# Squares of most norms on GpSimd, and a reordered start of the first FFN

**Profile.** The page is one execution under the profiler, slowest core; times in us unless marked ns, Lnnn a source line. Parts: engine busy times, 40 slices in busy tenths (PEclk is TensorE's granted clock), DMA queues, the critical chain, the costliest instruction groups (busy, mean ns, idle before and its releaser), DMA issues.

```text
span 3201.2 us, 47894 instructions; the slowest of 8 cores (3196.2 to 3201.2 us)
## 1 busy us (share of the span) xinstructions
PE 2748.9 (86%) x15656; PEld 1336.3 (42%) x15656; DVE 1667.9 (52%) x3263; ACT 912.7 (29%) x1845; POOL 341.8 (11%) x354
## 2 busy tenths in 40 slices
PE   1589999969995899999878999996577568999997
PEld 0245544434442455454333444442233334444443
DVE  1354444457885444444655454444666764455446
ACT  2421111252125411111454111125555654111114
POOL 1000000000000000000011000001556540000000
PEclk9799999989997999999988999997688889999998
DMA  9333123212522344222202353430200022122203
GB/s 203 72 53 51 30 40 53 40 29 46 85 40 51 67 66 71 38 51 34 47 7 40 66 86 67 73 60 7 47 3 8 8 40 40 21 35 45 40 1 113
DMA packets 39247, 158.07 MB, mean 49 GB/s; under 512 B 3616, under 2 KB 7328, under 8 KB 29344
## 3 DMA queue, kind: packets, MB, share of 16 engines
q0 software_dynamic: 24336, 127.12, 23.8%
q1 hardware_dynamic: 14672, 27.88, 3.0%
HBM read 272.52 MB, written 13.51 MB: 89 GB/s over the span
## 4 chain that ended last, share of the span: by engine, by line
PE 72%; DVE 10%; issue 7%; ACT 7%; DMA 2%; POOL 2%; DVEq 1%; ACTq 0%; SPq 0%; POOLq 0%
PE bk L683 49%; PE bk L718 18%; DVE TMPA L990 2%; DVE X L936 2%; PE bk L752 2%; DMA X<-xin 2%; ACT adar L903 1%; ACT Hb L893 1%; DVE STAT L1142 1%; PE bk L735 1%; ACT sq L881 1%; PE bk L812 1%; DVE TMPA L1122 1%; POOL TMPA L1212 1%; ACT L886 1%
## 5 line engine op out<-in xcount | busy, mean ns | idle before, releaser
L683 PE MATMUL bk<-Hb,ring 128*128 128x512 bf16 (+2 forms) x8720 | 1814.5, 361 | 41.6 <-DVE TMPA L1122 11.8
L683 PEld LDWEIGHTS bk<-Hb,ring 128*128 128x128 bf16 x8720 | 824.7, 99 | 918.2 <-issue 129.4
L1020 DVE TENSOR_TENSOR ab<-sg,bk 128x512 bf16<-128x512 f32 (+2 forms) x440 | 273.1, 621 | 1031.0 <-PE bk L683 950.7
L718 PE MATMUL bk<-ab,ring 128*128 128x512 bf16 (+2 forms) x3520 | 755.3, 353 | 39.2 <-DVE X L936 24.8
L867 ACT ACTIVATE sg<-bk 128x512 f32<-128x512 f32 (+2 forms) x440 | 239.2, 544 | 1588.1 <-PE bk L683 1587.8
L936 DVE SCALAR_TENSOR_TENSOR X<-bk,Gb,X 128x512 f32<-128x512 f32 x768 | 568.2, 749 | 98.6 <-PE bk L718 46.5
L718 PEld LDWEIGHTS bk<-ab,ring 128*128 128x128 bf16 x3520 | 328.5, 98 | 389.2 <-issue 63.9
L752 PE MATMUL bk<-sq,ONES 128*128 128x512 bf16 (+2 forms) x280 | 108.4, 399 | 221.3 <-ACT sq L881 220.6
L893 ACT ACTIVATE Hb<-TMPA,MODALL,Ab 128x512 bf16<-128x512 f32 (+1 forms) x256 | 188.8, 769 | 174.7 <-DVE TMPA L990 166.4
L1203 POOL DMA_DIRECT2D adar<-wada x72 | 38.1, 530 | 1494.2 <-PE bk L683 1446.7
L881 ACT ACTIVATE sq<-X 128x512 bf16<-128x512 f32 (+2 forms) x280 | 155.3, 576 | 127.9 <-PE bk L752 87.3
(11 more groups left out here) (104 smaller groups left out, 1221.6 us busy)
## 6 DMA issues: line engine op xcount, KB each, us to landing
ring<-wffn POOLq DMA_DIRECT2D x60, 1024.0 KB, 16.7
adar<-wada POOLq DMA_DIRECT2D x74, 512.0 KB, 5.3
X<-xin SPq DMA_DIRECT2D x4, 2048.0 KB, 35.9
ring<-wconv POOLq DMA_DIRECT2D x8, 1024.0 KB, 14.1
y<-X SPq DMA_DIRECT2D x8, 1024.0 KB, 4.3
ring<-wffn POOLq DMA_DIRECT2D x12, 512.0 KB, 10.6
ring<-wada POOLq DMA_DIRECT2D x6, 512.0 KB, 16.8
adar<-rope SPq DMA_DIRECT2D x4, 512.0 KB, 4.0
```

Of the source, the lines that this page charges most:

```text
L683: ins = e.matmul(out, w(kk), mv(kk), start=kk == 0, stop=kk == 7)
L718: ins = e.matmul(b[:, :t.n], Wd[:, f, u.i * 128:(u.i + 1) * 128], AB[u.ab % 2][:, f, :t.n], start=f == 0, stop=f == F - 1)
L1020: e.tensor_tensor(out=AB[u.ab % 2][:, u.i, :t.n], in0=SG[u.sg % 2][:, :t.n], in1=bank("U", u.U)[:, :t.n], op=ALU.mult).then_inc(u_read, 1)
```

**Timings so far.**

| what | value |
|---|---|
| time, median of 3 runs | 3205.47 us (3204.97 to 3205.7) |
| the profiled execution's own time | 3202.78 us |
| its span (slowest core, 7) | 3201.2 us |
| spans of the 8 cores | 3196.2 to 3201.2 us |
| mean granted TensorE clock, core 7 | 0.937 of full speed |
| TensorE matmul busy | 2748.9 us (86%) |
| VectorE busy | 1667.9 us (52%) |
| ScalarE busy | 912.7 us (29%) |
| GpSimd busy | 341.8 us (11%) |
| chain that ended last, by engine | PE 72%, DVE 10%, issue 7%, ACT 7%, DMA 2% |

**Task.**

```python
def _rmsnorm(x, g):
    x32 = x.astype(jnp.float32)
    y = x32 * lax.rsqrt(jnp.mean(x32 * x32, axis=-1, keepdims=True) + EPS)
    return (y * g.astype(jnp.float32)).astype(x.dtype)

def _modulate(h, shift, scale):
    return h * (1 + scale[:, None, :]) + shift[:, None, :]

def _adaln(c, w, b, n):                       # the modulation: w is 1024 x 9216 in each layer
    mod = jax.nn.silu(c) @ w + b
    return jnp.split(mod, n, axis=-1)

def _swiglu(h, wg, wu, wd):
    return (jax.nn.silu(h @ wg) * (h @ wu)) @ wd

# in each layer: FFN, then convolution (layer 0) or window attention (layer 1), then FFN;
# each of the three (and the shared K/V, and the output) has a norm of its own in front
h = _modulate(_rmsnorm(x, p['norm_g'][layer, 0]), sh1, sc1)
x = x + 0.5 * g1[:, None, :] * _swiglu(h, p['w_ffn_gate'][layer, 0], ...)
```

**Change tried.** Squares of the norms in front of the first FFN (tiles 2 to 4), the convolution, the second FFN, the shared K/V, the attention go to GpSimd, 184 of 280; they signal a semaphore of their own. Tile 1 of x is loaded when tile 0 has come, tile 2 when the first weights too have come, then tiles 3 and 4 one behind the other. The first eight `ada` units and tile 0's `hh` and `hs` stand in front of tile 1's squares and sums. The next four `ada` units, and the load of the second part's weights, stand behind tile 1's gate and up, and the steps of the first part are woven by hand.

```diff
@@ -111,6 +111,8 @@
         out = []
         for j in range(8):
             out.append(Unit("sq", t, j, norm=nm))
+
+            out[-1].pool = nm.sub not in ((1, 2), "final") and (nm.sub != (0, 0) or t.ti > 1)
             if j:
                 out.append(Unit("nm", t, j - 1, norm=nm))
         return out + [Unit("nm", t, 7, norm=nm)]
@@ -179,21 +181,22 @@
 
 
     order.append(Unit("load", part=f00[0]))
-    order.extend(squares(norms[0, 0], T0[0]) + [Unit("rs", T0[0], norm=norms[0, 0])])
-    order.extend(squares(norms[0, 0], T0[1]) + [Unit("rs", T0[1], norm=norms[0, 0])])
+
+    g = [ffn_step(f00[0], t) for t in T0]
+    S = [squares(norms[0, 0], t) for t in T0]
+    RH = [to_h(norms[0, 0], t) for t in T0]
+    order.extend(S[0] + RH[0][0])
     order.extend(ada_of[0, 0][:8] + [Unit("aload", k=8), Unit("aload", k=9), Unit("md", norm=norms[0, 0])])
-    order.extend(to_h(norms[0, 0], T0[0])[1])
-    order.append(Unit("load", part=f00[1]))
-    at(0, [], to_h(norms[0, 0], T0[1])[1] + squares(norms[0, 0], T0[2]))
-    for a, k in ((1, 2), (2, 3), (3, 4)):
-        r, h = to_h(norms[0, 0], T0[k])
-        at(a, r, h + (squares(norms[0, 0], T0[k + 1]) if k < 4 else []))
+    order.extend(RH[0][1] + S[1] + RH[1][0])
     queue += ada_of[0, 0][8:] + ada_of[0, 1]
-
-    def rate00(c):
-        return 4 if c == 0 else (1 if c >= 5 and c % 2 == 1 else 0)
-
-    normal(f00, ffn_step, (0, 1), rate00)
+    order.extend(weave(g[0][0], RH[1][1]))
+    order.extend(weave(g[1][0], S[2]) + [Unit("load", part=f00[1])] + adas(4))
+    order.extend(weave(g[0][1], RH[2][0] + RH[2][1]))
+    order.extend(weave(weave(g[2][0], g[1][1]), S[3] + RH[3][0] + RH[3][1]))
+    order.extend(weave(weave(g[3][0], g[2][1]), S[4] + RH[4][0] + RH[4][1]))
+    order.extend(weave(g[4][0], g[3][1]))
+    prev = g[4][1]
+    normal(f00[1:], ffn_step, (0, 1), lambda c: 1 if c % 2 == 0 else 0)
     queue += ada_of[0, 2]
     normal(cv, conv_step, (0, 2), lambda c: 1 if len(queue) else 0)
     order.append(Unit("cso"))
@@ -406,7 +409,7 @@
         ring_in = [sem("ring_in%d" % i) for i in range(2)]
         ada_in = [sem("ada_in%d" % i) for i in range(2)]
         head_in = [sem("head_in%d" % i) for i in range(6)]
-        sq_full, sq_used, rs_full = sem("sq_full"), sem("sq_used"), sem("rs_full")
+        sq_full, sqp_full, sq_used, rs_full = sem("sq_full"), sem("sqp_full"), sem("sq_used"), sem("rs_full")
         tmp_full, h_done, hs_done = sem("tmp_full"), sem("h_done"), sem("hs_done")
         dve_step, xs_done, tap_done = sem("dve_step"), sem("xs_done"), sem("tap_done")
         rope_in = [sem("rope_in%d" % i) for i in range(2)]
@@ -482,6 +485,7 @@
         tmp_free, sg_free, rs_of, rs_free, sums_no = {}, {}, {}, {}, {}
         h_now, h_read, x_now, ada_d = {}, {}, {}, {}
         z_end, z_no = {}, {}
+        sq_of, n_sq_by = {}, [0, 0]
         ab_md, mod_md = {}, {}
         qt_u = {0: 0, 1: 0}
         kv_tbl, q_tbl = {}, {}
@@ -554,6 +558,8 @@
                     sums_no[u.norm.no, ti] = n_sq // 8
                 u.no = n_sq
                 n_sq += 1
+                n_sq_by[u.pool] += 1
+                sq_of[u.no] = (sqp_full if u.pool else sq_full, n_sq_by[u.pool])
                 u.x = x_now[ti, u.i]
             if u.kind == "nm":
                 u.N = sums_no[u.norm.no, ti]
@@ -748,7 +754,7 @@
                 elif kind == "nm":
                     if u.i == 0 and u.N >= 1:
                         e.wait_ge(n_read, u.N)
-                    e.wait_ge(sq_full, u.no + 1)
+                    e.wait_ge(*sq_of[u.no])
                     e.matmul(bank("N", 0)[:, :t.n], ONES[:, :], SQ[u.no % 2][:, :t.n], start=u.i == 0, stop=u.i == 7).then_inc(sq_used, 1)
                 elif kind == "kk":
                     Wk, _ = kv_w(u.part)
@@ -874,7 +880,7 @@
                         j = 2 * u.part["p"] + u.i
                         e.wait_ge(u_read, u.U + 1)
                         e.activation(out=CVB[u.i][:, :t.n], in_=UB[u.i][u.z % 2][:, 0:t.n], func=AF.Identity, scale=VEC[:, CW + j:CW + j + 1]).then_inc(tap_done, 1)
-                elif kind == "sq":
+                elif kind == "sq" and not u.pool:
                     e.wait_ge(*u.x)
                     if u.no >= 2:
                         e.wait_ge(sq_used, u.no - 1)
@@ -1201,6 +1207,12 @@
                     if u.k - 2 in TABLES:
                         e.wait_ge(k_done, kk_last.no)
                     e.dma_start(out=ada_w(u.k), in_=wada_d[u.k].rearrange("p (k f) -> p k f", k=8)).then_inc(ada_in[u.k % 2], 16)
+                elif kind == "sq" and u.pool:
+                    e.wait_ge(*u.x)
+                    if u.no >= 2:
+                        e.wait_ge(sq_used, u.no - 1)
+                    xs = X[:, u.i, t.c0:t.c0 + t.n]
+                    e.tensor_tensor(out=SQ[u.no % 2][:, :t.n], in0=xs, in1=xs, op=ALU.mult).then_inc(sqp_full, 1)
                 elif kind in ("kk", "qq"):
                     t1, t2 = TMP[u.tmp % 3][:, :t.n], TMP[(u.tmp + 1) % 3][:, :t.n]
                     if kind == "kk":
@@ -1256,12 +1268,16 @@
 
             e.dma_start(out=VEC[:, 0:NV], in_=vec_d).then_inc(vec_in, 16)
             e.dma_start(out=TMP[0][:, 0:136].rearrange("p (j s) -> p j s", j=8), in_=cin).then_inc(c_in, 16)
-            for t in T0[:2]:
-                x_load(t)
-
+
+            x_load(T0[0])
+            e.wait_ge(x_in[0], 16)
+            x_load(T0[1])
             e.wait_ge(ring_in[0], ring_at[0])
-            for t in T0[2:]:
-                x_load(t)
+            x_load(T0[2])
+            e.wait_ge(x_in[2], 16)
+            x_load(T0[3])
+            e.wait_ge(x_in[3], 16)
+            x_load(T0[4])
             e.dma_start(out=SCS, in_=scin).then_inc(sc_in, 16)
             copied = n_y = 0
             for u in order:
```

**Predicted.** The prediction took TensorE to bound the kernel: 3205.5 us, minus 14 at the start, plus about 3 for the rest (some 10 saved on squares, some 13 lost around K/V and attention), gave 3194 us, range 3170 to 3217.

**Outcome.** The edit saved 1.3% of the run time.

The kernel takes 3164.8 us (3164.25, 3164.70 and 3164.92 us) where it took 3205.5: the ratio is 0.9872, 95% interval 0.9853 to 0.9892. The profiled execution's own time is 3164.25 us, its span 3162.7 us on core 3. The prediction was 3194 us with a range from 3170: the direction was right, but it forecast 11.5 us of the 40.8, and its range does not reach the measured time.

What follows compares the result with a forecast made beforehand.

Steps and rivals of the forecast that it cites:

- Taking squares to another engine could save some 10 us: Behind the start: sums wait 140.8 us for squares, partly behind other ScalarE work; another engine saves some 10 us.
- GpSimd's slower squares cost some 13 us at K/V and attention: Shared K/V and entering attention: eight GpSimd squares need about 10.6 us instead of 5, costing some 13 us.
- The start gives 14 us: Start: tile 0's gate and up begin 10 us earlier, not all kept; with fewer collisions, 14 us won.
- Fewer collisions in tiles 2 to 4 may give 7 us more: Start, tiles 2 to 4: fewer VectorE and ScalarE collisions may give 7 us more, within the start's 14 us.
- The other side: Dense stretches: tiles wait 5 us or so for GpSimd's squares, some 25 in all; about 3220 us; chance of slower 0.26.

**Why the prediction was wrong.**

Forecast were 3194 us: 14 us won at the start, 10 won by squares that no longer stand behind other ScalarE work, 13 lost around K/V and attention. Measured were 3164.8 us: on core 1 the start lost 12.2 us, the norms in front of the convolution and of the second FFN won 45.8, K/V and attention won 5.3. No term came out as forecast, and the errors partly cancel.

The main cause of the 40.8 us: in the kernel before, a square was late because it stood behind the normalised blocks of another tile in ScalarE's list, and TensorE waited for it. With the squares of the later norms on GpSimd and nothing else changed the kernel took 3151.6 us, 52.5 us less than the kernel before beside it (3204.1). With the whole change, but those squares waiting on GpSimd for the normalised blocks, it took 3256.6 us at the lowest, more than before; part of that is GpSimd itself, which stands still meanwhile. With all squares on ScalarE, only put ahead of those blocks, it took 3161.0 us, 42 us less than the kernel before beside it (3203.2). So the place in the list explains most of it; relief of ScalarE is not needed for a gain, and did not bring one by itself.

GpSimd and the order on ScalarE gain in different stages, though: in front of the convolution and the second FFN GpSimd gave 45.8 us and the order 23.3. There TensorE's waits for squares went from 69.7 to 3.4 us with GpSimd and only to 53.9 with the order. In the trace the squares that stay late with the order follow the inverse root, which itself follows normalised blocks of an earlier tile; no run took that away, so this half was not isolated. And from 160 to 2900 us the order took only 19 us off the waits for squares (140.8 to 122.2, core 1). The rest of its 42 us are some 9 us of other waits and 14 us of shorter matmuls, at a mean granted clock of 0.945 instead of 0.935.

Step by step:

- **"Taking squares to another engine could save some 10 us" of 140.8 us of waits.** This is the step that failed. The wait was read in the trace, and the 10 us was a guess: what stood in front of each late square was not looked up. In the trace before (core 3), 13 waits of 103.6 us in sum have a normalised block as ScalarE's operation right ahead of the square that ended the wait. After, the waits for squares are 67.6 us, and a long wait also cost clock: 16 matmuls took 4.95 us behind a wait of 7.19, 3.62 elsewhere, and the stage in front of the second FFN went from a granted clock of 0.86 to 0.94.
- **"GpSimd's slower squares cost some 13 us at K/V and attention".** A square of 512 columns takes 1102 ns on GpSimd where it took 627 on ScalarE (the forecast set 1330 ns for 512 columns against 576, a mean over smaller squares too). The cost is there: in these two stages TensorE waits 31 us for squares right behind GpSimd's rotation. It is hidden, because in the first part of each stage the squares came earlier, and the waits for them fell by 12 and by 15 us. So K/V gained 1.3 us in all, and the way into attention 4. The forecast had counted the loss and not the gain beside it. The Trainium skill, Perfetto Trace Analysis, Optimizing GPSIMD Operations, advises other engines where possible, since GpSimd is generally slower. The trace agrees on the operation, and the kernel's time goes the other way.
- **"The start gives 14 us".** This step failed too: the start lost 12.2 us on core 1. Tile 0's gate and up began at 64.81 us, not at about 60, because tile 1's x came later now that it is requested behind tile 0's (its first square ran at 58.78 us, before at 51.61). That the two blocks of the modulation would stand behind the second part's weights was foreseen; that they would come at about 105 us "as before" was wrong: the first is multiplied at 120.12 us. The load went out at 91.74 us instead of 62.69, 29 us later and not 15 to 20, since GpSimd's squares in front of it were paced by sums woven into tile 1's gate and up, which itself waited for its normalisation until 77.33 us. With the two blocks requested ahead of the load the start gained 5.9 us, and the kernel took 3144.5 us.
- **"Fewer collisions in tiles 2 to 4 may give 7 us more".** No run shows such a gain. With the blocks requested first, their second one is multiplied at 104.05 us, as before (103.92), with tile 1's gate and up, two times some 3.6 us, already behind it; the start gains 5.9 us in all, so the woven steps gave nothing on top. TensorE's waits for normalised blocks in the first 200 us went from 13.8 us before to 31.5 after (core 3), and stay at 31.5 with the blocks requested first.
- **The other side, "25 us lost to GpSimd's squares, 3220 us".** A total like that came only from the kernel whose GpSimd squares were made to wait for the normalised blocks.

**What to carry to other kernels.**

When one engine waits for a short operation of another, look at what stands in front of that operation in its engine's list: an operation that needs only old data, queued behind one that waits for a third engine, takes over that engine's delay. Moving it ahead in the list, or to an idle engine, can be worth far more than its own duration, even if that engine is slower. The new engine has a list as well: here the squares that stood behind GpSimd's rotation were late again. And an engine that issues loads in program order should not get work that is paced by the engine which the loads feed: a load behind it goes out that much later, and whatever is queued behind the load later still.

**What the runs showed of the hardware.**

VectorE's normalisation of 512 columns (two float32 inputs in SBUF) took 712 ns on average before, 769 ns after, with the squares on GpSimd beside it, and 712 ns again when those squares waited until it was done (729 ns with all squares on ScalarE, put first). The groups of before, of after, and of the kernel with waiting squares (core 3):

```profile
L990 DVE TENSOR_TENSOR TMPA<-X,rs 128x512 f32<-128x512 f32 x208 | 143.4, 712 | 24.6 <-ACT rs L888 19.6 <-POOL ab L1230 4.0 <-POOL KV L1222 0.8
```

```profile
L996 DVE TENSOR_TENSOR TMPA<-X,rs 128x512 f32<-128x512 f32 x208 | 154.7, 769 | 24.5 <-ACT rs L894 19.6 <-POOL ab L1242 4.0 <-POOL KV L1234 0.9
```

```profile
L997 DVE TENSOR_TENSOR TMPA<-X,rs 128x512 f32<-128x512 f32 x208 | 143.0, 712 | 26.2 <-ACT rs L895 21.2 <-POOL ab L1246 4.0 <-POOL KV L1238 0.9
```

The single operations say more than these means. Those that no GpSimd instruction overlaps in time take 684 ns on average and 694 at most, before (185 of 208) and after (154). The 31 that overlap a GpSimd square after take 1065 ns on average. GpSimd's own squares that overlap one of these normalisations take 1239 ns on average, and 1061 otherwise. So the two engines slow each other while both work on SBUF; in the mean it is 8% of this VectorE operation, and 208 x 57 ns is 12 us of VectorE, which is not the bound. The Trainium skill, Perfetto Trace Analysis, Optimizing Scalar/DVE Operations, says that GpSimd and VectorE share an SBUF read port, so that moving work between the two might not help. The measured overlap agrees with the shared port; here the work came from ScalarE, and it did help.
